# V product of the experts: weights stationary and V's rows moving in 512 columns

### What is the reference?

```python
def block(args):
    xb, ib, gb = args
    h = jnp.einsum('md,med->me', xb, u_tab[ib])
    return jnp.einsum('me,med->md', gb * jax.nn.gelu(h, approximate=False), v_tab[ib])
...
for i in range(DEPTH):
    ...
    h = h + peer(rms_norm(h, ln_ffn_g[i]), peer_wq[i], peer_subkeys[i], peer_u[i], peer_v[i])
    e = rms_norm(p[i] @ ple_wp[i], ple_norm_g[i])
    h = h + jax.nn.sigmoid(h @ ple_wg[i]) * e
```

### What does the change do?

The roles in the V product are exchanged: a block of 128 tokens of the weights is stationary, and 512 of a slab's 1024 values move. Each slab takes 2 halves x 3 token blocks x 3 passes. The sums lie with tokens on partitions, in six full banks; at the end ScalarE copies them to memory, TensorE turns them back in blocks of 128 x 128 (24 more transposes per layer), and VectorE adds the turned banks to the residual. The first half is turned behind the second half's first token block. One semaphore of the mixer's gates is folded into another, with the counts adapted.

```diff
+        y_sb = place("y_sb", [P, 2, NTD, T], F32, [late])
...
+        Y_BANK = ((0, 1, 4), (6, 7, 5))
+        Y_TURNED = (0, 1, 2, 3, 4, 6, 7, 5)
...
-                for k in range(KD):
+                act.wait_ge(S["w_ready"], NKEYS)
+                for half in range(2):
+                    for t in range(NTD):
+                        act.wait_ge(S["v_summed"], NTD * half + t + 1)
+                        nc.scalar.activation(y_sb[:, half, t, :], bank[Y_BANK[half][t]][:], ACT.Copy
+                                             ).then_inc(S["y_copied"], 1)
+                        if half == 1:
+                            res_high(t)
+                for k in range(NTD, KD):
                     res_high(k)
...
-                def values(j, r, kd, first, last):
+                def values(r, half, t, first, last):
 
                     slot = (S_V + r) % RING
-                    return three_pass(bank[kd][:, 0:TD], whi[slot][:, kd, :], wlo[slot][:, kd, :], w_hi[r % WR][:],
-                                      w_lo[r % WR][:], first, last)
+                    toks = slice(t * P, (t + 1) * P)
+                    cols = slice(4 * half, 4 * half + 4)
+                    return three_pass(bank[Y_BANK[half][t]][:], w_hi[r % WR][:, toks], w_lo[r % WR][:, toks],
+                                      whi[slot][:, cols, :], wlo[slot][:, cols, :], first, last)
...
-                        for kd in ((0, 1, 4, 5, 6, 7, 2, 3) if first else range(KD)):
-                            if first and kd == 5:
-                                pe.wait_ge(S["e_scaled"], KD)
-                            if first and kd == 2:
-                                pe.wait_ge(S["u_gelu"], NKEYS)
-                            last = values(it * 8 + r, r, kd, first, False)
+                        for half in range(2):
+                            for t in range(NTD):
+                                if first and Y_BANK[half][t] == 5:
+                                    pe.wait_ge(S["e_scaled"], KD)
+                                last = values(r, half, t, first, False)
                         last.then_inc(s_used, 1)
+
+                def turn_back(half):
+
+                    pe.wait_ge(S["y_copied"], NTD * (half + 1))
+                    for kd in range(4 * half, 4 * half + 4):
+                        if kd == 2:
+                            pe.wait_ge(S["u_gelu"], NKEYS)
+                        out = bank[Y_TURNED[kd]]
+                        for t in range(NTD):
+                            i = nc.tensor.transpose(out[:, t * P:(t + 1) * P],
+                                                    y_sb[:, half, t, kd % 4 * P:(kd % 4 + 1) * P], ident)
+                            if kd == 4 and t == 0:
+                                i.then_inc(s_used, 1)
+                        if kd == 0:
+                            pe.wait_ge(S["acc_ready"], 1)
+                        nc.tensor.transpose(out[:, TD:T], acc_sum[:, kd, :], ident).then_inc(S["y_ready"], 1)
...
-                for kd in range(KD):
-                    before_last = values(NKEYS - 2, 6, kd, False, False)
-                    last = values(NKEYS - 1, 7, kd, False, True)
-                    if kd == 0:
-                        pe.wait_ge(S["acc_ready"], 1)
-                    nc.tensor.transpose(bank[kd][:, TD:T], acc_sum[:, kd, :], ident).then_inc(S["y_ready"], 1)
+                for half in range(2):
+                    for t in range(NTD):
+                        before_last = values(6, half, t, False, False)
+                        values(7, half, t, False, True).then_inc(S["v_summed"], 1)
+                        if half == 1 and t == 0:
+                            turn_back(0)
                 before_last.then_inc(s_used, 1)
-                last.then_inc(s_used, 1)
+                turn_back(1)
...
-                    V.tensor_tensor(res[:, k, :], res[:, k, :], bank[k][:], ALU.add).then_inc(S["v_added"], 1)
+                    V.tensor_tensor(res[:, k, :], res[:, k, :], bank[Y_TURNED[k]][:], ALU.add).then_inc(S["v_added"], 1)
```

More of the change, by code:

```diff
@@ L290, in trunk @@
         h_sb = [place(f"h_sb{i}", [P, HB, TD], F32, m) for i in range(2)]
+        y_sb = place("y_sb", [P, 2, NTD, T], F32, [late])
         mp = [m[0]]
+        assert late + 2 * NTD * T * 4 <= m[0]
         p_sb = place("p_sb", [P, 2, T], F32, mp)
@@ L356, in trunk @@
             win_evac z_made early_evac rstd_in_ready conv_acc conv_done conv_chain bat_ready bat_copied ba_ready wba_hi_ready wba_lo_ready
-            gate_act gate_dve gcol_ready lam_dve lam_act
+            gate_act gate_dve gcol_ready lam_dve
             nat_ready nat_copied
@@ L365, in trunk @@
             xnat_ready xnat_copied rows_ready gath_used acc_zero tok_dots tok_gelu tok_ready acc_ready
-            e_scaled y_ready u_gelu w_ready w_hi_ready w_lo_ready v_added
+            e_scaled v_summed y_copied y_ready u_gelu w_ready w_hi_ready w_lo_ready v_added
             wg_evac wp_evac p_hi_ready p_lo_ready ple_dve layer_res""".split()
@@ L699, in decay_step @@
                         act.wait_ge(S["lam_dve"], 2)
-                        nc.scalar.activation(lam[:, 66:68], lam[:, 64:66], ACT.Exp).then_inc(S["lam_act"], 1)
+                        nc.scalar.activation(lam[:, 66:68], lam[:, 64:66], ACT.Exp).then_inc(ga, 1)
                         act.wait_ge(S["gate_dve"], 4)
                         nc.scalar.activation(gsm[:, 4, :], gsm[:, 4, :], ACT.Exp).then_inc(ga, 1)
-                        act.wait_ge(ga, 3)
+                        act.wait_ge(ga, 4)
                         nc.scalar.activation(gsm[:, 4, :], gsm[:, 4, :], ACT.Ln, bias=one_col).then_inc(ga, 1)
@@ L876, in _ @@
                 act.wait_ge(S["nat_copied"], 12)
-                act.wait_ge(S["gate_act"], 6)
+                act.wait_ge(S["gate_act"], 7)
                 act.wait_ge(S["gate_dve"], 9)
@@ L1634, in decay_step @@
                     elif i == 1:
-                        dve.wait_ge(S["gate_act"], 4)
+                        dve.wait_ge(S["gate_act"], 5)
                         V.tensor_tensor(gsm[:, 5, :], gsm[:, 3, :], gsm[:, 4, :], ALU.add).then_inc(gd, 1)
@@ L1640, in decay_step @@
                                                ALU.mult, ALU.mult).then_inc(gd, 1)
-                        dve.wait_ge(S["lam_act"], 1)
+                        dve.wait_ge(S["gate_act"], 3)
                         V.tensor_tensor(lam[:, 68:69], lam[:, 66:67], lam[:, 67:68], ALU.subtract).then_inc(S["lam_dve"], 1)
@@ L1652, in decay_step @@
                         V.tensor_tensor(gsm[:, 8, :], gsm[:, 15, :], gsm[:, 14, :], ALU.subtract).then_inc(gd, 1)
-                        dve.wait_ge(S["gate_act"], 5)
+                        dve.wait_ge(S["gate_act"], 6)
                         V.tensor_tensor(gsm[:, 11, :], gsm[:, 0, :], gsm[:, 7, :], ALU.mult).then_inc(gd, 1)
```

### What does the profiler show before the change?

One profiled execution on the slowest core, in us unless ns is written; L12 is line 12 of the kernel. 1 busy time (PEld: TensorE's weight loads), 2 busy tenths in 40 slices (PEclk: granted clock), 3 DMA queues, 4 the chain that ended last, 5 costly groups with the idle time before them and its releaser, 6 DMA issues.

```text
span 3533.1 us, 59685 instructions
## 1 busy us (share of the span) xinstructions
PE 3450.6 (98%) x19944; PEld 3254.5 (92%) x19944; DVE 2779.7 (79%) x5688; ACT 1571.4 (44%) x2511; POOL 1151.3 (33%) x860
## 2 busy tenths in 40 slices
PE   8999999999999999999999899999999999999998
PEld 6877799999999999999988778999999989999997
DVE  7357588898997888888773666888889978888886
ACT  5344433336785333333443444333377753333333
POOL 0000012227775345444100000122177753554450
PEclk9999999999999999999999999999999999999999
DMA  4200244458999999999432002444589999999992
GB/s 148 80 19 1 68 140 145 144 166 289 345 336 358 344 368 388 377 381 380 163 102 78 7 1 78 147 150 148 173 320 337 343 356 355 379 380 376 386 365 95
DMA packets 266843, 814.19 MB, mean 230 GB/s; under 512 B 24880, under 2 KB 107056, under 8 KB 263088
## 3 DMA queue, kind: packets, MB, share of 16 engines
q1 hardware_dynamic: 93168, 339.06, 26.7%
q0 software_dynamic: 73728, 268.47, 20.7%
q10 hardware_dynamic: 99776, 204.50, 16.2%
HBM read 709.17 MB, written 102.76 MB: 230 GB/s over the span
## 4 chain that ended last, share of the span: by engine, by line
PE 89%; DVE 4%; DMA 3%; ACT 1%; issue 1%; POOL 0%; ACTq 0%; DVEq 0%; SPq 0%
PE bank L455 25%; PE bank L456 25%; PE bank L457 25%; PE bank L1509 5%; PE bank L1275 2%; DMA gath<-slabs,rows_of 1%; DMA gath<-u_rows,rows_of 1%; PE bank L514 1%; PE bank L490 1%; PE bank L1465 1%; PE bank L1376 1%; PE bank L1375 1%; DMA hidden_dram<-hst 1%; PE bank L1204 1%; PE bank L1187 0%
## 5 line engine op out<-in xcount | busy, mean ns | idle before, releaser
L452 DVE TENSOR_TENSOR wlo<-raw,whi 128x1024 fp32r<-128x1024 f32 x628 | 794.8, 1266 | 406.8 <-ACT whi L406 377.0
L455 PE MATMUL bank<-act_hi,whi 128*128 128x384 f32 (+1 forms) x2848 | 1010.3, 355 | 6.3 <-ACT hst L931 3.3
L456 PE MATMUL bank<-act_lo,whi 128*128 128x384 f32 (+1 forms) x2848 | 998.5, 351 | 0.0
L457 PE MATMUL bank<-act_hi,wlo 128*128 128x384 f32 (+1 forms) x2848 | 998.2, 351 | 0.0
L406 ACT ACTIVATE whi<-raw 128x1024 fp32r<-128x1024 f32 x628 | 665.9, 1061 | 722.5 <-PE bank L457 703.0
L455 PE MATMUL bank<-w_hi,whi 128*128 128x384 f32 x2048 | 685.5, 335 | 2.6 <-DVE w_lo L2161 2.6
L457 PE MATMUL bank<-w_hi,wlo 128*128 128x384 f32 x2048 | 684.1, 334 | 0.0
L456 PE MATMUL bank<-w_lo,whi 128*128 128x384 f32 x2048 | 684.1, 334 | 0.0
L622 POOL TENSOR_TENSOR onehot<-onehot,cidx 128x800 f32<-128x800 f32 x56 | 123.9, 2244 | 1443.1 <-DVEq L2035 1443.1
L455 PEld LDWEIGHTS bank<-act_hi,whi 128*128 128x128 f32 x2848 | 537.1, 189 | 39.0 <-ACT hst L931 3.6
L635 POOL DMA_INDIRECT gath<-slabs,rows_of x256 | 436.4, 1705 | 403.7 <-DVE acc L2196 355.7
(11 more groups left out here) (322 smaller groups left out, 3917.9 us busy)
## 6 DMA issues: line engine op xcount, KB each, us to landing
raw<-slabs SPq DMA_DIRECT2D x636, 512.0 KB, 4.8
hidden_dram<-hst ACTq DMA_DIRECT2D x256, 192.0 KB, 4.0
gates_dram<-stage ACTq DMA_DIRECT2D x24, 2048.0 KB, 7.5
h_sb<-hidden_dram ACTq DMA_DIRECT2D x64, 768.0 KB, 8.2
g_sb<-gates_dram ACTq DMA_DIRECT2D x32, 1536.0 KB, 18.8
gath<-u_rows,rows_of POOLq DMA_INDIRECT x256, 7.9
gath<-slabs,rows_of POOLq DMA_INDIRECT x256, 9.1
res<-x_t SPq DMA_DIRECT2D x2, 1024.0 KB, 7.1
```

The costliest lines, as they stand in the source:

```text
L452: nc.vector.tensor_tensor(wlo[k][:], raw[k][:], whi[k][:].bitcast(F32), ALU.subtract).then_inc(s_slab_lo, 1)
L455: nc.tensor.matmul(out, a_hi, b_hi, start=first, stop=False)
L456: nc.tensor.matmul(out, a_hi, b_lo, start=False, stop=False)
L457: return nc.tensor.matmul(out, a_lo, b_hi, start=False, stop=last)
```

### How long did it take before?

| | |
|---|---|
| time, median of 3 (lowest to highest) | 3531.97 us (3530.44 to 3535.03) |
| the profiled execution: time, span | 3535.0 us, 3533.1 us |
| busy: PE, PEld, DVE, ACT, POOL | 98%, 92%, 79%, 44%, 33% |
| chain that ended last, by engine | PE 89%, DVE 4%, DMA 3% |
| V product: matmuls of 384 columns, mean of one | 3 x 2048, 334 ns |
| DMA, mean over the span | 230 GB/s |

### Faster or slower?

Run time stayed within half a per cent, down by 0.31%.

The changed kernel takes 3522.44 us (median of 17 runs, 3517.27 to 3532.71), the kernel before, on the same chips, 3532.7 us (median of 17, 3527.38 to 3543.34). The ratio is 0.9969 with a 95% interval of 0.9959 to 0.998: faster by 0.2% to 0.4%, about 10 us.

The account below looks back on a forecast made before the run. TensorE was taken to bound the V product: -20.5 us from fewer matmuls, +5.4 us for transposes and +2 us for copy waits gave -13 us, 3519 us, range 3513 to 3529 us.

Parts of the forecast that it names:

- A slab goes from 4.16 to 4.08 us: V product: 18 matmuls of 226.7 ns replace 24 of 173.3 ns, saving 0.08 us per slab, 20.5 us over 256 slabs.
- The weight loads don't set the pace: V product: left unsaid in the forecast, which took 226.7 ns per 512-column matmul from the input projection.
- 24 more transposes cost 2.7 us per layer: End of each layer's V product: each added transpose costs about 0.113 us, 5.4 us for both layers.
- The wait for the last copy costs 1.0 us per layer: Each layer's end: TensorE waits for ScalarE's copy of the last bank before turning the second half; 2 us in all.
- TensorE hardly waits in this stage, and so the whole 20.5 us count: V product: the matmuls start back to back on the path, so all 20.5 us saved shorten the kernel.
- A DMA share of 1.02 is queueing rather than a limit: V product: the share of 1.02 at 387 GB/s is no limit, as TensorE doesn't wait for data.
- counter-case: V product: DMA can't move a slab's data in under 4.16 us, giving 3539 us; slower had chance 0.05.

### Why was the prediction right in direction and somewhat high in size?

Predicted were 3519 us, 13 us less than before; measured were 3522.44 us, 10 us less. The main cause of the 10 us is the fixed part of a matmul. In the V product a matmul of 384 columns started every 173.3 ns, one of 512 columns every 226.7 ns, and with the 512 columns split into two of 256 one started every 120.0 ns. At 2.4 GHz (granted clock 1.00) the columns alone take 160.0, 213.3 and 106.7 ns; 13.3 ns remain in all three. The columns per slab are 9216 either way, so 18 matmuls in place of 24 save 6 x 13.3 ns = 0.08 us per slab, 20.5 us over the 256 slabs of both layers. With the roles exchanged but 256 columns moving (36 matmuls per slab) the V product took 556.9 us per layer, the kernel before 534.9 us and the changed one 528.7 and 530.9 us: it is the number of matmuls that counts, and the exchange of roles only makes the wide form possible.

- *A slab goes from 4.16 to 4.08 us.* Right: the starts in the changed kernel are 226.7 ns apart. The 512-column rate was read from another stage of the same kernel, the input projection, and held in this one. The Trainium skill ("TensorE: Matmul & The Clock Gate", section "Wait — 56ns, not 53.3ns?") states a fixed cost of about 2.5 ns per matmul at the full clock; by that the change would have saved 6 x 2.5 x 256 ns, an estimate of 3.8 us. The trace doesn't agree: the part is 13.3 ns here, for matmuls that each load their own weights, and the measurement decides.
- *The weight loads don't set the pace.* The sum took this without saying it. The load row was busy for all of a 50 us window before, and for 41.41 us after, which looks like a limit taken away. It isn't: with the moving 512 columns split into two of 256, it was busy for 300.00 of 300.00 us while a matmul and its load, recorded at 192 ns, came every 120 ns. So the records of loads overlap each other, as those of matmuls do.
- *24 more transposes cost 2.7 us per layer.* Right: 16 transposes took 1.66 us in a row, 0.104 us each, 2.5 us for 24.
- *The wait for the last copy costs 1.0 us per layer.* Right, a little high: 1.08 us from start to start, of which 0.23 us is a matmul's own, leaves 0.85 us.
- *TensorE hardly waits in this stage, and so the whole 20.5 us count.* This is the step that missed. Each layer has one wait for VectorE's weights, behind a transfer that lands late. Before it was 1.26 and 1.32 us, in the changed kernel 1.75 and 2.36 us, 0.5 and 1.0 us more. With 256 columns moving, at 4.32 us per slab, there was none, so these waits grew with TensorE's pace. In layer 2 VectorE stood as long for its gather as before (3.81 and 3.75 us), but it was 1.0 us less ahead of TensorE when it stopped: at the same slab 34 TensorE came 2.7 us sooner and VectorE's stop only 1.7 us. TensorE came out of this wait at half clock (0.50, 1.2 GHz) and took 3.52 us for eight starts instead of 1.81 us. That makes 3.2 us (0.5 + 1.0 + 1.7) that the sum didn't have. The transposes and the copy cost some 0.7 us less than it took for them, which by luck hides part of the miss; a few tenths of a microsecond between the -13 us and the -10.2 us of the two stages are left over. The matmuls at half clock start 0.43 us apart, where 512 columns alone take 426.7 ns. The Trainium skill ("TensorE: Matmul & The Clock Gate", section "Wait — 56ns, not 53.3ns?") states that the fixed cost only shows at 2.4 GHz. The trace agrees in this: the 13.3 ns aren't there at 1.2 GHz.
- *A DMA share of 1.02 is queueing rather than a limit.* The runs speak against it, though it changed little here. With a sixth of the matmuls left out TensorE needed only 3.40 us per slab, but the stage stayed at 4.02 us per slab and 392 GB/s, VectorE waiting, nearly always for transfers, for 45 of 450 us. Whether their rate or the four gathers in flight set this pace stays open. The counter-case, that the transfers can't follow below 4.16 us, was in any case near: as the kernel issues them, the floor lies at about 4.02 us, just under the 4.08 us that TensorE now takes. The change fitted into the 0.14 us that were left, and used up 0.08 of it.

In sum, per layer and by the traces: -10.2 us for the narrower slab time, +2.5 for the transposes, +0.9 for the copy, and +0.5 in layer 1 or +2.7 in layer 2 for the mid-stage wait with its clock: -6.3 and -4.1 us, measured -6.2 and -4.0.

That the mid-stage wait hangs on when the gathered rows are added, and not on the change's own order of matmuls, is shown in part: with two of these rows moved from the first group of eight slabs that adds them to the last two groups, the wait went from its place in both layers and the V product took 527.1 and 528.3 us, but a wait of 1.38 us came up in layer 2, in the stretch that now adds twelve rows. Each is one profiled execution, and the time of that kernel, 3522.34 us, can't be told from the changed one's. Why layer 1 waited for the load of the hidden values, and not for a gather as before, stays open.

### What carries over to other kernels?

Read a matmul's price from the distance between starts of the same form elsewhere in the trace, not from its duration (334 and 389 ns here, for 173.3 and 226.7 ns of pace) and not from a load row that is full. Where the columns are given, fewer and wider matmuls save the fixed part of each, 13.3 ns here, and a turn of the result back must be paid from that. Before a stage is made faster, look for the next limit: leaving out some of the bounding engine's work shows it in one run, and here it lay only 0.06 us per slab behind the gain. A stall of another engine that was hidden before can come into the open when the engine behind it gets faster.

### What did the runs show of the hardware?

- In the changed kernel a wait of 2.36 us in front of a matmul was followed by 3.5 us at the half clock in layer 2; one of 1.75 us in layer 1, and those of 1.26 and 1.32 us before, were not.
- At the half clock the fixed 13.3 ns vanish: the starts are 0.43 us apart, the 512 columns' own time.
- A DMA share of 1.00 to 1.02 went with 381 GB/s (300 us of the V product before), 387 GB/s (the changed kernel) and 392 GB/s (450 us with a sixth of the matmuls left out), one of 0.97 with 367 GB/s (with 256 columns moving): the share went up and down with the rate and didn't tell how much room was left.
